# A two-layer hybrid decoder on one core: packed rotation, rows turned before the last quarter, and GpSimd's low parts and gate products on VectorE

## The diff under test

It has eight parts. **(1)** `y_low` (eight) and `rg_products` (two halves for each of two groups) leave GpSimd; VectorE does them at chosen places (`y_low`, `gated_input`, and a*a inside `one_minus_a2`). **(2)** B's rotary is packed: ACT copies the 32 rotating dims of four heads into the partitions of one 128x256 tile (`packed`, in the buffer `dmask`), two copies for each PSUM bank; VectorE shuffles and multiplies 128x256 and adds four 32x256 pieces. **(3)** The three turns of rows stand in front of the last quarter of the slab before, and `turned_at` spreads the eight blocks over four PSUM banks so that ACT and VectorE use different ones. **(4)** The prologue's ten warm-up calls before the first slab go; five and three stand before its two sets of eight turns. **(5)** `filled` counts the first tile of a T slab by itself, half a quarter earlier. **(6)** In D, `ahead(k, 1)` stands before the second half of q's rotary. **(7)** In B's second group, mem's rows are turned after two quarters of v, and ACT's Sqrt table and copies move. **(8)** The last cross attention interleaves query products, scores, probabilities and values with each other and with the first products of the last slab, whose quarters are taken in another order; the final norm goes tile by tile, with a part of its scaling on GpSimd and four output DMAs for three.

```diff
             kind = SLABS[n][2]
+            if kind == "T" and u == 0:
+                eng.wait_ge(first_tile_filled, ROW_SLABS.index(n) + 1)
+                return
             eng.wait_ge(quarter_used, 4 * n + (2 * u + 2 if kind == "F" else 2 * half + 2 if kind == "W" else 4))
 
...
+        def turned_at(k):
+            return head[k % 4][:, S * (k // 4):S * (k // 4) + S]
 
...
                                    accum_out=st[:, 32 + c:33 + c]).then_inc(probs, 1)
 
+            def turn_rows_packed(n, u, w, s):
+
+                filled(act, n, u)
+                if w == 0 and u == 0:
+                    act.wait_ge(k_ready, SLABS[n][3])
+                for h in range(2):
+                    a = 64 * u + 32 * h
+                    act.activation(packed[a:a + 32, 2 * w, :], bank(n, u)[0:32, S * h:S * h + S], ACT.Copy)
+                copy_bank(n, u, W[:, w, 512 * u:512 * u + 512], s)
```

On VectorE (`rope_moba`, `y_low`, the gate's products, and D's order):

```diff
-                dve.tensor_tensor(t32, t32, sin, ALU.mult)
-                dve.tensor_tensor(x32, x32, cos, ALU.mult)
-                dve.drain()
-                dve.tensor_tensor(x32, x32, t32, ALU.add).then_inc(done, 1)
+                dve.tensor_tensor(y, y, trig[:, 3, :], ALU.mult)
+                dve.drain()
+                for h in range(4):
+                    a = 32 * h
+                    last = dve.tensor_tensor(blocks(w)[0:32, h, :], x[a:a + 32, :], y[a:a + 32, :], ALU.add)
+                last.then_inc(done, 1)
+
+            def y_low(i):
+
+                G = i % 4
+                dve.wait_ge(y_hi_ready, i + 1 + 2 * (i >= 4))
+                dve.tensor_tensor(y_lo[:, 4 * G:4 * G + 4, :], y_src(i), y_hi[:, 4 * G:4 * G + 4, :].bitcast(F32),
+                                  ALU.subtract).then_inc(y_lo_ready, 1)
 
...
+            def gated_input(g):
+
+                dve.wait_ge(igate_ready, g + 1)
+                dve.tensor_tensor(blocks(4), blocks(4), conv_out(g), ALU.mult)
+
             def one_minus_a2(g):
 
-                dve.wait_ge(a_squared, g + 1)
+                dve.wait_ge(decay_ready, g + 1)
+                dve.drain()
+                dve.tensor_tensor(conv_out(g), blocks(5), blocks(5), ALU.mult)
+                dve.drain()
                 dve.scalar_tensor_tensor(out=blocks(3), in0=conv_out(g), scalar=1.0, in1=blocks(3), op0=ALU.add,
                                          op1=ALU.mult).then_inc(one_minus, 1)
...
                 rope_full(q, 0, 0, q_ready, 4 * g + 1)
                 ahead(q, 3)
                 ahead(k, 0)
+                ahead(k, 1)
                 rope_full(q, 1, 0, q_ready, 4 * g + 2)
-                ahead(k, 1)
                 ahead(k, 2)
                 rope_full(k, 0, 1, k_ready, 4 * g + 3)
                 ahead(k, 3)
                 if g == 0:
+                    gated_input(1)
                     one_minus_a2(1)
+                else:
+                    y_low(6)
                 ahead(v, 0)
                 rope_full(k, 1, 1, k_ready, 4 * g + 4)
                 ahead(v, 1)
                 ahead(v, 2)
                 ahead(v, 3)
+                if g == 0:
+                    y_low(4)
                 centred_rows(v, 0)
```

On TensorE (turns, prologue, first cross, last cross):

```diff
+            def turn_rows(src, norm):
+
+                pe.wait_ge(normed, 2 * norm)
+                for b in range(4):
+                    for k in (b, b + 4):
+                        for t in range(T):
+                            last = pe.transpose(turned_at(k)[:, P * t:P * t + P], src[:, t, P * k:P * k + P], ident[:])
+                    last.then_inc(turned, 1)
 
...
+                warm_up(3 if t else 5)
+                pe.wait_ge(row_normed, 2 * t + 2)
+                for b in range(4):
+                    for k in (b, b + 4):
+                        last = pe.transpose(turned_at(k)[:, P * t:P * t + P], mem_rows[:, t, P * k:P * k + P], ident[:])
+                    if t:
                         last.then_inc(turned, 1)
...
+                nk, nq, nv, no = (slab("XA0", c) for c in "kqvo")
+                pe.wait_ge(mn_lo_ready, KC)
+                slab_f(nk, [0, 1, 2], x=(y_hi, y_lo))
+                turn_rows(W[:, 0:2, :], 2)
+                slab_f(nk, [3], x=(y_hi, y_lo))
+                for q in range(4):
...
+                query(0)
+                query(1)
+                score(0, 1)
+                query(2, range(0, 5))
+                score(1, 1)
+                query(2, range(5, KC))
+                query(3, range(0, 1))
+                turn_probs(0, 1)
+                query(3, range(1, 2))
+                score(2, 1)
+                query(3, range(2, 5))
+                pe.wait_ge(v_ready, 16)
+                values(0, 1)
+                turn_probs(1, 1)
+                query(3, range(5, 7))
+                values(1, 1)
+                query(3, range(7, KC))
+                turn_probs(2, 1)
+                score(3, 1)
+                pe.wait_ge(y_lo_ready, 11)
+                last_products(0, 0)
+                values(2, 1)
+                last_products(0, 1)
+                turn_probs(3, 1)
+                last_products(1, 0)
+                values(3, 1)
+                last_products(1, 1)
+                pe.wait_ge(y_lo_ready, 12)
+                for t in range(T):
                     for q in (2, 3):
-                        quarter_t(no, q, y_hi, y_lo, KC + 2 * (q % 2), half=1)
-                else:
-                    last_half(no)
```

More of the change, by code:

```diff
@@ new lines, in first_cross, with last_cross @@
+                ahead(nv, 3)
+                v_rows(nv)
+                turned_probs(8 + 3, 2, 512)
+                turned_probs(8 + 4, 3, 512)
+                for u in range(2):
+                    cross_high(0, u)
+            def last_cross():
+                nv, nq, no = (slab("XA1", c) for c in "vqo")
+                ahead(nv, 0)
+                norm_high(4)
+                for q in range(1, 4):
+                    ahead(nv, q)
+                xT_high(3, 16, "xa_norm", KC)
+                ahead(nq, 0)
+                v_rows(nv)
+                act.preload_act_table(ACT.Exp)
+                query(nq, 0)
+                ahead(nq, 1)
+                query(nq, 1)
+                softmax_exp(24 + 2, 0, False)
+                ahead(nq, 2)
+                query(nq, 2)
+                softmax_exp(24 + 4, 1, False)
+                turned_probs(12 + 1, 0, 512)
+                softmax_exp(24 + 6, 2, False)
+                turned_probs(12 + 2, 1, 512)
+                cross_high(1, 0)
+                query(nq, 3)
+                turned_probs(12 + 3, 2, 512)
+                ahead(nq, 3)
+                softmax_exp(24 + 8, 3, False)
+                ahead(no, 0)
+                turned_probs(12 + 4, 3, 512)
+                cross_high(1, 1)
@@ L1367, in out_stage @@
                     gated_b(1)
-                for q in range(4):
-                    ahead(n + 1, q)
+                ahead(n + 1, 0)
+                if layer:
+                    y_low(7)
+                ahead(n + 1, 1)
+                if layer == 0:
+                    y_low(3)
+                ahead(n + 1, 2)
+                ahead(n + 1, 3)
                 ahead(n + 2, 0)
@@ L1506, in stage_d @@
                 if g:
+                    y_low(5)
                     gated_d(0)
@@ new lines, in last_cross, with query @@
+            def last_cross():
+                nv, nq = (slab("XA1", c) for c in "vq")
+                pe.wait_ge(mn_lo_ready, KC * 3)
+                slab_t(nv, [0, 1, 2], x=(y_hi, y_lo))
+                turn_rows(W[:, 0:2, :], 4)
+                slab_t(nv, [3], x=(y_hi, y_lo))
+                def query(q, ks=range(KC)):
+                    quarter_f(nq, q, norm=3 if q == 0 else None, four_banks=True, ks=ks)
+                query(0)
[26 more added lines that the diff above has]
+                pe.wait_ge(y_lo_ready, 12)
+                for t in range(T):
@@ L1929, in _ @@
             out_proj("OUT0", 0)
-            cross(0)
+            first_cross()
             pe.wait_ge(mn_lo_ready, 2 * KC)
-            slab_f(slab("XA1", "k"), x=(y_hi, y_lo))
+            slab_f(slab("XA1", "k"), [0, 1, 2], x=(y_hi, y_lo))
             turn_rows(W[:, 0:2, :], 3)
+            slab_f(slab("XA1", "k"), [3], x=(y_hi, y_lo))
             def gates(g):
```

562 lines of the change are left out of this document (253 added, 309 removed).

## The program it belongs to

```python
for layer in range(2):
    xn = rms_norm(x, norm[layer])
    if layer == 0:   # A = HGRN2 gated recurrence, B = MoBA attention with rotary
        y = concat(head_rms_norm(hgrn2(q, f, i)), moba(rotary(q), rotary(k), v))
    else:            # C = conv + RG-LRU scan, D = retention with rotary, group norm
        y = concat(rglru(conv(cx)), head_group_norm(retention(rotary(q), rotary(k), v)))
    x = x + (y * silu(z)) @ w_out            # q, k, v, z, ... = xn @ w_in
    x = x + cross_attention(rms_norm(x, xa_norm), rms_norm(mem, xa_mem_norm))
return rms_norm(x, final_norm)
# RG-LRU: a = exp(log_a); u = sqrt(1 - a*a) * input_gate * xf; h = scan(a, u)
# MoBA's rotary turns the first 32 of 128 dims of each head
```

## The kernel as it stood

| what | us |
|---|---|
| runs: median of 3 (lowest, highest) | 602.48 (601.41, 602.52) |
| profiled execution | 601.55 |
| its span, first to last instruction | 599.8 |
| TensorE busy | 584.4 |
| VectorE busy | 418.6 |
| ACT busy | 379.6 |
| GpSimd busy | 57.1 |

### Its profile

One profiled execution on the slowest core, in us unless ns is written; L12 is line 12 of the kernel. 1 busy time (PEld: TensorE's weight loads), 2 busy tenths in 40 slices (PEclk: granted clock), 3 DMA queues, 4 the chain that ended last, 5 costly groups with the idle time before them and its releaser, 6 DMA issues.

```text
span 599.8 us, 9656 instructions
## 1 busy us (share of the span) xinstructions
PE 584.4 (97%) x3883; PEld 536.2 (89%) x3883; DVE 418.6 (70%) x620; ACT 379.6 (63%) x563; POOL 57.1 (10%) x51
## 2 busy tenths in 40 slices
PE   7999999999999999999999999999999999999985
PEld 7999989999899898889988999999899998888964
DVE  6789479347965885566656774788996962776654
ACT  7764585257267665655766747869848728566762
POOL 7130005001001000100000001104120100100000
PEclk9999999999999999999999999999999999999999
DMA  9756354445535463465434545236543654366101
GB/s 287 235 182 224 117 165 141 141 141 210 171 111 167 148 249 140 146 229 187 141 141 158 193 149 185 97 138 224 194 141 140 214 207 142 102 199 247 49 2 70
DMA packets 51836, 97.83 MB, mean 163 GB/s; under 512 B 1356, under 2 KB 7760, under 8 KB 51792
## 3 DMA queue, kind: packets, MB, share of 16 engines
q1 hardware_dynamic: 51248, 96.87, 47.5%
q10 hardware_dynamic: 160, 0.27, 0.1%
q0 software_dynamic: 384, 0.08, 0.1%
HBM read 96.16 MB, written 1.05 MB: 162 GB/s over the span
## 4 chain that ended last, share of the span: by engine, by line
PE 77%; DVE 8%; ACT 8%; DVEq 3%; issue 2%; ACTq 1%; DMA 1%
PE proj L1602 13%; PE proj L1603 12%; PE proj L1604 12%; PE proj L1621 10%; PE proj L1622 10%; PE proj L1623 10%; PE head L1770 3%; DVE w_lo L975 3%; ACT w_hi L441 2%; PE head L1859 1%; DVE work L1227 1%; ACT junk L449 1%; DVEq L1226 1%; ACT work L806 1%; DVE v_rows L1413 1%
## 5 line engine op out<-in xcount | busy, mean ns | idle before, releaser
L975 DVE TENSOR_TENSOR w_lo<-raw_weights,w_hi 128x1024 fp32r<-128x1024 f32 x174 | 224.0, 1302 | 121.8 <-ACT w_hi L441 119.8
L441 ACT ACTIVATE w_hi<-raw_weights 128x1024 fp32r<-128x1024 f32 x176 | 184.6, 1058 | 119.2 <-PE proj L1604 63.0
L1602 PE MATMUL proj<-xT_hi,w_hi 128*128 128x256 f32 x760 | 219.7, 289 | 0.7 <-DVE xT_lo L999 0.7
L1604 PE MATMUL proj<-xT_hi,w_lo 128*128 128x256 f32 x760 | 215.0, 283 | 0.0
L1603 PE MATMUL proj<-xT_lo,w_hi 128*128 128x256 f32 x760 | 214.9, 283 | 0.0
L1602 PEld LDWEIGHTS proj<-xT_hi,w_hi 128*128 128x128 f32 x760 | 145.6, 192 | 2.8 <-issue 2.4
L1603 PEld LDWEIGHTS proj<-xT_lo,w_hi 128*128 128x128 f32 x760 | 145.7, 192 | 1.0 <-issue 0.7
L1604 PEld LDWEIGHTS proj<-xT_hi,w_lo 128*128 128x128 f32 x760 | 145.6, 192 | 0.0
L1621 PE MATMUL proj<-w_hi,y_hi 128*128 128x512 f32 x184 | 73.2, 398 | 0.0
L1623 PE MATMUL proj<-w_lo,y_hi 128*128 128x512 f32 x184 | 71.7, 390 | 0.0
L1622 PE MATMUL proj<-w_hi,y_lo 128*128 128x512 f32 x184 | 71.6, 389 | 0.0
(11 more groups left out here) (271 smaller groups left out, 730.8 us busy)
## 6 DMA issues: line engine op xcount, KB each, us to landing
raw_weights<-in_ev_w_in_dram SPq DMA_DIRECT2D x15, 2048.0 KB, 8.7
raw_weights<-in_od_w_in_dram SPq DMA_DIRECT2D x12, 2048.0 KB, 7.9
raw_weights<-in_ev_w_out_dram SPq DMA_DIRECT2D x4, 2048.0 KB, 7.8
raw_weights<-in_xa_wkv_dram SPq DMA_DIRECT2D x4, 2048.0 KB, 7.8
raw_weights<-in_od_w_out_dram SPq DMA_DIRECT2D x4, 2048.0 KB, 7.8
raw_weights<-in_xa_wq_dram SPq DMA_DIRECT2D x2, 2048.0 KB, 9.2
raw_weights<-in_xa_wo_dram SPq DMA_DIRECT2D x2, 2048.0 KB, 8.0
raw_weights<-in_ev_w_in_dram SPq DMA_DIRECT2D x4, 512.0 KB, 7.7
```

Of the source, the lines that this page charges most:

```text
L441: act.activation(ring_quarter(w_hi, n, q), raw_quarter(n, q), ACT.Copy).then_inc(hi_ready, 1)
L975: dve.tensor_tensor(ring_quarter(w_lo, n, q), raw_quarter(n, q), ring_quarter(w_hi, n, q).bitcast(F32), ALU.subtract).then_inc(lo_ready, 1)
L1602: pe.matmul(dst, wh[:, k, :], x_hi[:, k, :], start=(k == 0), stop=False)
L1604: last = pe.matmul(dst, wl[:, k, :], x_hi[:, k, :], start=False, stop=(k == KC - 1))
```

## Timing with the edit

Change in run time: -1.1%.

The change runs in **595.26 us** (median of 4 runs, 595.23 to 595.57) against 601.94 (4 runs); the ratio is 0.989, 95% interval 0.9873 to 0.9908. Forecast were 594.7 and a range of 592.4 to 599.0. The profiled execution took 595.23 with a span of 593.0, against 601.55 and 599.8. The span is 6.8 us shorter; the execution only 6.3, because 2.2 us now lie outside the span where 1.75 did.

What follows compares the result with a forecast made beforehand. TensorE, working 584.4 of 599.8 us, was taken as the bound, with 15.4 us of gaps. Terms 1.1 + 0.6 + 2.0 + 1.3 + 0.55 - 0.2 + 2.4 = 7.75 took the median 602.48 to 594.7, range 592.4 to 599.0.

Steps and rivals of the forecast that it cites:

- The turns: Three turns of rows before a slab's last quarter: 0.67 us saved at each, 2.0 in all [1.3 to 2.1].
- the first cross: First cross attention: the 0.5 us wait of the values for v_rows goes, 0.55 gained [0 to 0.6].
- B0: B's first group: packed rope ends two TensorE waits, for w_lo and at the scores; 1.1 us gained [0.7 to 1.15].
- The other-side rival: Each of 12 operations moved to VectorE delays something TensorE waits for: 6.8 us slower, 609.2; chance 0.04.
- VectorE's total stays about even: Moved operations add 14.5 us to VectorE; an end to GpSimd's stretching of its operations was to offset that.
- C and D0: Stage C and D's first group: an old w_lo stall of 0.64 goes, a new 0.85 comes; -0.2 us [-0.9 to +0.7].
- some 0.65 later: ACT's w_hi of v's third quarter in D0, ending at 421.5 before, delayed by a² in front of 1-a² in C1.
- the tail: From last matmul start to the end: 6.6 us as before; growth was named as a sign of being wrong.
- the last cross: Last cross attention: four waits, 3.6 us with empty pipe, mostly filled by interleaving; 2.4 gained with the tail [1.2 to 2.6].
- The half-rate rival: First slab: TensorE stays at slow pace through the second quarter, prologue's gain lost; 596 to 598.9 us, chance 0.10.
- B1: B's second group: the scores' 0.55 us rope wait goes, a w_lo ends only 0.2 early; 0.6 gained [0.1 to 0.62].
- the prologue: Opening: moved warm-ups and bank-by-bank work bring q1's products from 15.63 to near 14.3 us; 1.3 gained [0 to 1.5].

Runs made afterwards that it cites:

- turn_after: The change with the three turns of rows put back behind the last quarter of the slab before, the order over four PSUM banks kept; 597.01 us.
- rope_wide: The change with the rotary as before: no packing copies on ACT, VectorE's shuffle, products and addition 32x1024 wide; 597.9 us.
- gpsimd_again: The change with the eight y_low and four gate products back on GpSimd at their old places; 595.18 us.
- tail_first_tile: The change with factor and scaling of the first 128 rows before VectorE's last addition, and GpSimd's output quarter sent before the second tile's; 594.97 us.
- last_plain: The change with the four first pieces of the last slab's products behind the last values, not between values and turned probabilities; 599.89 us.
- no_warm: The change without the five and three warm-up calls in the prologue, the first six kept; 596.08 us.

## Afterwards

### Why the prediction held, and what was off

**Right in place and nearly in size.** The breaks of TensorE that were forecast to go went. The turns (2.11 for 2.0), the first cross (0.70 for 0.55) and B0 (1.44 for 1.1) came where they were laid out, each a little above the upper bound stated for it; turn_after shows the place to be 1.5 of the first, rope_wide shows the third. For the first cross the evidence is that the v_rows wait is gone; no run takes the earlier count of the first tile back. The other-side rival is gone: with y_low made twice 1.3 to 1.6 were lost, not 8.8. "VectorE's total stays about even" was right for the move (3.7 less), and gpsimd_again shows that the move by itself gains nothing in the span.

**Luck in the median.** The sum of 7.75 stands for 6.32, 1.4 too much: for the profiled execution 593.8 was forecast and 595.23 came. That the median is only 0.6 off is luck in the base: the forecast stood on a median of 602.48 of three runs, and the four beside the change gave 601.94.

**Mis-sized: C and D0, -0.2 forecast, -0.74 measured.** The stall that goes went (0.64), though not by the order alone: gpsimd_again has the new order too and still loses 0.40 there. Place and chain of the new one were right, its size not: 0.85 was forecast, 1.39 came. The step that was short is "some 0.65 later" for ACT's w_hi, and the pipe. In the change that w_hi is

```profile
416.53 1.04 ACT L446 ACTIVATE w_hi<-raw_weights 128x1024 fp32r<-128x1024 f32 x1
```

and ends at 417.57. The stage begins 4.81 earlier than before (395.88, 391.07), so on the clock of before that is 422.38, 0.90 later than the 421.48 of the earlier trace rows. The chain itself took what I laid out, 417.60 to 423.73, 6.13 for 6.05; 0.25 from ACT, 0.08 from the chain and 0.16 of empty pipe, which I had added to the old stall and not to the new one, make up most of the 0.54.

**The stretch by GpSimd was read too small.** The prediction took 0.77 from the w_lo at 145.75. That is what was left of the GpSimd operation beside it (144.24 to 146.64) and no measure of the stretch; the same trace has, in D's first group,

```profile
411.38 3.44 DVE L975 TENSOR_TENSOR w_lo<-raw_weights,w_hi 128x1024 fp32r<-128x1024 f32 x1
```

beside a GpSimd operation that runs from 410.31 to 413.74, 2.2 more than alone. So in D's first group the silence of GpSimd is worth more than the sum gave it.

**Wrong step: the tail "is 6.6, add, square, root, scale and an output DMA as before".** It is 7.22, and a longer tail is what the prediction itself named as a sign of being wrong. I had counted the chain for the last tile and not the transfers: GpSimd's and VectorE's pieces of the first tile come out beside those of the second, and the four DMAs share one throughput. tail_first_tile takes back 0.55. Up to the last matmul the last cross gained 2.50 alone; last_plain, which takes a part of the interleaving back, loses its two waits and more.

**Not in the sum at all: 0.48 outside the span.** I took 1.75 as a constant. It was constant in all runs of the kernel before, but it goes with GpSimd's list, which the change shortened: eight memsets bring it back.

**The half-rate rival** did not come in the change's first trace (the second quarter 0.12 apart), but its mechanism is real three times over, each with the granted clock beside it: in no_warm behind 2.58 us of waiting, in the change itself behind 2.22 us when the weights landed late, and in last_plain behind 2.11. The waits of 0.5 to 0.7 in the kernel before were not followed by it, so what I set against the rival holds only for waits as short as those; and "the granted clock stands at 1.00" was a blank in the record. The Trainium skill (TensorE: Matmul & The Clock Gate, Part 1) says that an idle engine goes back to half rate; these rows agree.

**B1 and the prologue** were within their bounds (0.41 in 0.1 to 0.62, 0.98 in 0 to 1.5). B1's margin of 0.2 turned into a wait of 0.19, and the table load in front of w_hi was its cause: the run with the load behind w_hi has no wait there (its two other edits lie in D and in the tail).

### What to carry to other kernels

When one engine is 97% busy, list its breaks, and for an edit on another engine compare the end of its chain with the moment that engine asks; totals of busy time did not show it here. An operation moved onto an engine belongs into a gap in which that engine already waits: the same three operations cost 1.4 us as a block and nothing when spread over three such gaps. After any change of the last stage, draw the output transfers too, and compare the time outside the span.

### What the runs showed of the hardware that I had not expected

- A wait of 2.11 us on TensorE was followed by a granted clock of 0.68 and 0.63 in the windows from 576 to 581 and by products 0.43 apart, in four of five runs by their times and mean clocks; four waits of 0.5 to 0.7 within 9 us were followed by none of it. Waits of 2.22 and 2.58 us in the opening were followed by 0.50.
- A w_lo beside GpSimd operations took 3.43 us instead of 1.22, a rope multiply 1.78 instead of 0.68.
- The time outside the span was 2.2 to 2.3 us with 42 GpSimd instructions and 1.7 to 1.8 with 50 to 54; eight memsets of 128x4 made a program 0.6 us faster (593.39 to 592.8), 0.5 of it outside the span.
- Four output transfers of 256 KB sent within 1.1 us moved together at some 380 GB/s, 2.8 us for 1.05 MB.
